# One piece in four of an up projection multiplied in fp32 without splitting it

### What does this kernel compute?

```python
def _conv_ffn(h, w_up, conv_w, conv_b, w_down):
    u, gv = jnp.split(h @ w_up, 2, axis=-1)
    u = conv_w[0] * _shift_prev(u) + conv_w[1] * u + conv_w[2] * _shift_next(u) + conv_b
    return (jax.nn.silu(u) * gv) @ w_down

def _trunk(x, c, P):
    ...
        h = _rmsnorm(x, ng[2]) * (1 + sc_f) + sh_f
        f = _conv_ffn(h, P['ffn_up'][l], P['ffn_conv_w'][l], P['ffn_conv_b'][l], P['ffn_down'][l])
        x = x + g_f * _rmsnorm(f, ng[3])
```

### What was edited?

In each group of the last up projection the fourth piece (`whole`) is no longer split. TensorE waits for its load and multiplies the raw fp32 piece by the unsplit fp32 rows `ho`, with 2 products of 512 columns in place of 6. ScalarE and VectorE skip such a piece. The split buffers are dealt out in turn to the pieces that are split, so from here on a piece may get another buffer. The load that reuses a whole piece's buffer waits for TensorE's use of it.

```diff
+def whole(n):
+
+    return P_UP1 <= n < P_DOWN1 and (n - P_UP1) % 4 == 3
+
+def highs(n):
+
+    return sum(1 for m in range(n + 1) if not whole(m))
...
-        piece_part = [(2, 3, 0)[(n - P_RWO) % 3] if n in scan_pieces else n % NSPLIT for n in range(NPIECE)]
-        part_before = [max((m for m in range(n) if piece_part[m] == piece_part[n]), default=None) for n in range(NPIECE)]
+        piece_part = [(2, 3, 0)[(n - P_RWO) % 3] if n in scan_pieces else (highs(n) - 1) % NSPLIT for n in range(NPIECE)]
+        part_before = [max((m for m in range(n) if piece_part[m] == piece_part[n] and not whole(m)), default=None) for n in range(NPIECE)]
+        arrival = lambda n: (piece_in[raw_slot[n]], 16 * (raw_turn[n] + (raw_slot[n] < BATCH)))
...
-                        wait_lows(sp, raw_before(n))
+                        if whole(raw_before(n)):
+                            sp.wait_ge(w_used, raw_before(n) + 1)
+                        else:
+                            wait_lows(sp, raw_before(n))
...
+                    if whole(n):
+                        pe.wait_ge(*arrival(n))
+                        for y_ in range(2):
+                            k, o = 2 * x + y_, y_ * BANK
+                            last = mm(ps[0:NT, 2 + j % 4, :], ho[:, k, :], raw_slots[raw_slot[n]][:, o:o + BANK], start=False,
+                                      stop=(k == KT - 1))
+                        last.then_inc(w_used, 1)
+                        continue
...
             def high(n):
 
-                act.wait_ge(piece_in[raw_slot[n]], 16 * (raw_turn[n] + (raw_slot[n] < BATCH)))
+                if whole(n):
+                    return
+                act.wait_ge(*arrival(n))
...
-                if on_vector(n):
-                    dve.wait_ge(w_hi, n + 1)
+                if on_vector(n) and not whole(n):
+                    dve.wait_ge(w_hi, highs(n))
```

More of the change, by code:

```diff
@@ L165, in on_vector @@
     return n < P_KV or n >= P_UP1 or n % 2 == 1
+def whole(n):
+    return P_UP1 <= n < P_DOWN1 and (n - P_UP1) % 4 == 3
+def highs(n):
+    return sum(1 for m in range(n + 1) if not whole(m))
 def lows(n):
-    return sum(1 for m in range(n + 1) if on_vector(m) == on_vector(n))
+    return sum(1 for m in range(n + 1) if on_vector(m) == on_vector(n) and not whole(m))
 MORE_FROM = P_Q + 6
```

### What does the profiler show before the change?

How to read it: one execution, slowest core, us unless ns; L and a number is a source line. 1 busy time by engine, 2 the same in 40 slices (tenths; PEclk the granted TensorE clock), 3 DMA queues, 4 the chain that set the end, 5 groups by cost and what they waited for, 6 DMA issues and landing times.

```text
span 913.5 us, 23057 instructions; the slowest of 8 cores (901.0 to 913.5 us)
## 1 busy us (share of the span) xinstructions
PE 789.0 (86%) x10022; PEld 611.6 (67%) x10022; DVE 519.6 (57%) x970; ACT 450.9 (49%) x826; POOL 125.0 (14%) x179
## 2 busy tenths in 40 slices
PE   3999987767888788887898899999999858988896
PEld 1699975545566555655577899999887735755453
DVE  0387845434344443534255777777444664689995
ACT  1555442334354334433435655555435645588874
POOL 0000003331423324141000000000001341100000
PEclk9999999788797797888999999999999978999998
DMA  8997441553435344342342456556664552389960
GB/s 271 336 326 239 129 137 59 187 182 112 152 106 195 100 163 146 137 164 90 131 140 72 139 185 185 185 184 186 186 196 151 183 184 70 138 260 314 312 219 12
DMA packets 37828, 156.71 MB, mean 172 GB/s; under 512 B 4448, under 2 KB 6304, under 8 KB 31200
## 3 DMA queue, kind: packets, MB, share of 16 engines
q1 hardware_dynamic: 37728, 155.24, 51.7%
HBM read 154.80 MB, written 0.26 MB: 170 GB/s over the span
## 4 chain that ended last, share of the span: by engine, by line
PE 39%; ACT 8%; DVE 8%; issue 2%; POOLq 0%; POOL 0%; ACTq 0%; DVEq 0%
PE ps L1109 6%; PE ps L1150 5%; PE ps L1151 5%; PE ps L1152 5%; PE ps L1214 4%; ACT split_w L1301 3%; PE ps L1283 3%; PE ps L966 2%; DVE split_w L1705 2%; PE ps L609 1%; ACT squares L1535 1%; ACT conv L1672 1%; PE ps L1245 1%; PE ps L872 1%; DVE h_lo L2062 1%
## 5 line engine op out<-in xcount | busy, mean ns | idle before, releaser
L1705 DVE TENSOR_TENSOR split_w<-raw_w,split_w 128x1024 fp32r<-128x1024 f32 x143 | 175.2, 1238 | 56.5 <-ACT split_w L1301 55.9
L1301 ACT ACTIVATE split_w<-raw_w 128x1024 fp32r<-128x1024 f32 x149 | 155.5, 1053 | 50.1 <-PE ps L1109 30.8
L1150 PE MATMUL ps<-h_hi,split_w 128*128 128x256 f32 x352 | 99.9, 284 | 1.4 <-DVE h_lo L2062 1.3
L1151 PE MATMUL ps<-h_lo,split_w 128*128 128x256 f32 x352 | 99.6, 283 | 0.0
L1152 PE MATMUL ps<-h_hi,split_w 128*128 128x256 f32 x352 | 99.6, 283 | 0.0
L1150 PEld LDWEIGHTS ps<-h_hi,split_w 128*128 128x128 f32 x352 | 67.6, 192 | 1.9 <-DVE h_lo L2062 1.0
L1152 PEld LDWEIGHTS ps<-h_hi,split_w 128*128 128x128 f32 x352 | 67.6, 192 | 0.0
L1151 PEld LDWEIGHTS ps<-h_lo,split_w 128*128 128x128 f32 x352 | 67.6, 192 | 0.0
L1283 PE MATMUL ps<-split_w,ho_hi 128*66 128x512 f32 x176 | 55.8, 398 | 8.8 <-DVE split_w L1705 8.4
L609 PE MATMUL ps<-late_unit,csil 128*32 128x256 f32 x640 | 56.2, 482 | 6.9 <-DVE k_all L1832 3.7
L1313 ACT ACTIVATE unit_row<-ps 128x256 f32<-128x256 f32 x48 | 18.2, 380 | 83.1 <-PE ps L609 72.4
(11 more groups left out here) (308 smaller groups left out, 1678.3 us busy)
## 6 DMA issues: line engine op xcount, KB each, us to landing
late_unit<-in_ada_w SPq DMA_DIRECT2D x40, 1024.0 KB, 5.1
raw_w<-in_up SPq DMA_DIRECT2D x68, 512.0 KB, 3.9
raw_w<-in_down SPq DMA_DIRECT2D x36, 512.0 KB, 4.0
raw_w<-in_proj_w SPq DMA_DIRECT2D x24, 512.0 KB, 11.0
first_unit<-in_ada_w SPq DMA_DIRECT2D x8, 1024.0 KB, 18.9
more_w<-in_up SPq DMA_DIRECT2D x9, 512.0 KB, 5.7
raw_w<-in_rw_o SPq DMA_DIRECT2D x8, 512.0 KB, 3.6
raw_w<-in_at_q SPq DMA_DIRECT2D x6, 512.0 KB, 4.5
```

The costliest lines, as they stand in the source:

```text
L1150: mm(bank(up_bank(t, x)), wh[:, o:o + P], h_hi[:, k], start=(k == 0), stop=False)
L1151: mm(bank(up_bank(t, x)), wh[:, o:o + P], h_lo[:, k], start=False, stop=False)
L1301: A(split_w[:, piece_part[n], 0], raw_slots[raw_slot[n]], ACT.Copy).then_inc(w_hi, 1)
L1705: V.tensor_tensor(split_w[:, piece_part[n], 1], raw_slots[raw_slot[n]], split_w[:, piece_part[n], 0].bitcast(F32), ALU.subtract).then_inc( ...
```

### What were the times without the change?

| | |
|---|---|
| Time, median of 3 | 913.25 us |
| Profiled execution | 915.29 us, span of its slowest core 913.5 us (cores 901.0 to 913.5) |
| TensorE busy | 789.0 us (86%) |
| VectorE busy | 519.6 us (57%) |
| ScalarE busy | 450.9 us (49%) |
| DMA | 156.71 MB, mean 172 GB/s |
| Last up projection | products start from 798.0 to 871.6 us |
| Granted TensorE clock, 798 to 900 us | 1.00 (0.79 from 900 to 913 us) |

### What was expected?

TensorE was taken to stall on VectorE's subtraction, then to set the pace: 9.9 us of stalls less 4.4 for longer products and 0.9 staying leaves 4.6 us, perhaps 1 more; predicted 908.0 us, between 904.5 and 912.5.

### Did it help?

Change in run time: -0.59%.

The kernel takes 907.0 us, the median of 12 runs, beside 914.06 us for the kernel before (12 runs). The ratio is 0.9941, with a 95% interval of 0.9917 to 0.9965, so it is 0.6% faster, about 5.4 us.

A forecast was written before the change was run, and what follows sets the result against it.

The forecast's parts named there:

- TensorE stood still for a subtraction: Last up projection: TensorE waits for VectorE to write the next piece's low half, 8.4 us of stalls in the stretch.
- would set the pace afterwards: Last up projection after the change: TensorE sets the pace, at 6.2 us a group where it was 6.80.
- one loop of copy, taps, gate and subtraction: Last up projection: one copy (1.06 us) and one subtraction (1.22 us) fewer, earlier buffer reuse; loop below 6.2 us a group.
- What the longer products give back: Unsplit fp32 products on TensorE: 0.90 us each, a whole piece 1.80 us instead of 1.40; 11 x 0.4 = 4.4 us.
- The first stall: TensorE's first, longer stall in the last up projection: about 0.9 us of it stays.
- the start of the down projection: Where the down projection begins: perhaps 1 us more saved, since VectorE gets there less late.
- The sum: Last up projection: 9.9 us of stalls can go, 4.4 come back, about 0.9 stays; 4.6 us saved, perhaps 1 more.
- The way to the other side: Four-pass products lower the granted clock; at 0.85 a group takes 7.3 us, kernel about 919; slower by over 0.5%: 0.08.

### Why the prediction held, and which of its steps were off

**The main cause.** The kernel is faster because two loops of waits, each 6.80 us or close to it per group of four weight pieces, are both opened at once, and TensorE, which needs 6.14 us, sets the pace instead. One loop runs through TensorE and a split buffer that is copied into again. The other runs through VectorE, which had four subtractions, the taps and the gate to do in each group. With the whole piece's copy and subtraction left out but the split buffers dealt out as before, a group still took 6.80 us and the kernel 1.0002 times as long as before (0.9951 to 1.0053). With the buffers dealt out as in the change but the copy and an operation of VectorE in the subtraction's place kept, a group took 6.69 us and the kernel 1.0009 times as long (0.9956 to 1.0061). With both, it is 6.14 us and 0.9941 (0.9917 to 0.9965). The ends of the intervals overlap, so it is the lengths that settle it: from the first product of the up projection to the last 114 products of the down projection (the stage in what follows) it is 80.8 to 80.9 us before, 81.1 to 81.2 with the work alone left out (on its six cores at a granted clock of 1.00), 79.6 with the buffers alone, and 74.2 to 74.3 with both.

**That TensorE stood still for a subtraction, and would set the pace afterwards: right.** Its idle time released by the subtraction fell from 8.4 to 0.9 us in the stage, and the chain that ended last now stays on TensorE there.

**That one copy and one subtraction taken out, and the later reuse of buffers, shorten one loop of copy, taps, gate and subtraction: half the picture.** The prediction put both into one loop. They act on two different ones, which were tied within about 0.1 us, and either alone buys at most 0.11 of the 0.66 us a group. The copy taken out was on neither loop: before, ScalarE had waited 11.2 us for TensorE ahead of one row of copies alone. That what is left would come out below 6.2 us was said without a sum, and held narrowly: with six fp32r products in place of the two fp32 ones, a third loop, from the transposes through taps, SiLU, gate and subtraction back to the transposes, measured 6.05 us.

**What the longer products give back: too dear.** The prediction priced an fp32 product of 512 columns at 0.90 us, so that a whole piece would take 0.40 us more than a split one, 4.4 us in 11 groups. Among the other products it takes 1.72 us against 1.40, so 0.32 more and 11 x 0.32 = 3.5 us. The 0.90 was the busy time of four such products, 3.6 us, divided by four, and that counts the modelled end of the last record, which overhangs. The trace of the kernel before had the right price in the same eight records (duration, first and last start):

```profile
L1167 PE MATMUL ps<-x_tok,own_ct x8: 592/592/592, 706.6 to 709.6; 128*66 128x512 f32 x8
```

Seven distances in 3.00 us (706.63 to 709.63) are 0.43 us a record, 0.86 us a product. The page "FP8 and Floating Point Precision" of the Trainium skill, section "TensorE Precision Notes", says that true fp32 takes four passes through the array. In the trace after the change one of these products takes 1.72 / 2 = 0.86 us, 3.7 times the 0.23 us between fp32r products of the same width, which agrees nearly if an fp32r product is taken as one pass.

**And most of that price was hidden.** With six fp32r products from a fixed tile in the whole piece's place, which leaves the piece's values out, a group fell only from 6.14 to 6.05 us, as the subtraction ends last again. The fp32 products cost the stage 1.1 us, not 3.5 (74.3 us against 73.2).

**The first stall, and the start of the down projection: about right.** The prediction left 0.9 us of TensorE's first stall, which is 2.09 us before, and hoped for 1 us more at the end, both without a sum. The stall is 0.89 us. From the last but one transposes to the last 114 products of the down projection it is 9.20 us after (861.48 to 870.68) and 9.96 before (868.81 to 878.77), 0.8 us less.

**The sum.** The prediction had 4.6 us, and perhaps 1 more, for 908.0 us. The stage is 6.5 us shorter in the trace: 8 x 0.66 = 5.3 us in the steady groups, 0.4 in what is ahead of them, 0.8 at the end. With 3.5 us for the products in place of 4.4, the prediction's own sum with the 1 us at the end comes to 6.5 us too. The measured ratio makes 5.4 us, with an interval of 3.2 to 7.6 us that holds both. The sum counted how long TensorE stood still, and didn't depend on how many loops made it wait; so its nearness says nothing for the one loop, and that the same edit also opened the loop that the prediction didn't have was luck.

**The way to the other side: not seen.** The prediction's main risk was that the fp32 products would lower the granted clock over the stage. After the change it is 1.00 on all eight cores from 800 to 870 us, as before.

### What carries over to other kernels?

A chain of waits shows one loop, the one that ended last by a few hundredths of a microsecond; an engine whose timeline has no gap over the same period is a second one, and nothing is gained until both are opened. When a change frees work and also moves buffers, undo each alone: here the work alone shortened nothing and the buffers alone 1.2 us of the stage, where both took 6.5. A dearer instruction on an engine that is waiting costs only what goes beyond the next loop, so look for that loop's length before adding up durations. Price such an instruction by the distance between starts, not by busy time, where the records overlap.

### What was not expected of the hardware?

In the run with the work left out and the buffers as before, two cores of a die went through this stage at a granted clock of 0.81, the others at 1.00. It isn't a mean of the clock's two levels, which stand as 1.00 and 0.50 in the traces. It is one stretch in the trace's record of the clock, from 750.6 to 892.5 us on core 2 and from 750.3 to 892.8 us on core 3, and no other core of any trace here has that value. Windows of core 2 and then of core 0, on the same die (length, busy time of TensorE, its weight loads, VectorE, ScalarE and GpSimd, then the granted clock, DMA share and GB/s):

```profile
720.00:740.00 20.00, 12.28 (x44) 7.01 (x45) 9.07 (x10) 9.25 (x26) 5.45 (x3) 0.70 0.53 157
...
800.00:820.00 20.00, 19.64 (x73) 10.08 (x73) 14.39 (x29) 12.33 (x20) 0.00 (x0) 0.81 0.91 267
```

```profile
720.00:740.00 20.00, 14.18 (x48) 7.72 (x47) 12.87 (x9) 6.03 (x7) 8.22 (x4) 0.73 0.51 189
...
760.00:780.00 20.00, 18.25 (x111) 13.35 (x111) 11.12 (x11) 10.62 (x16) 5.52 (x5) 1.00 0.45 158
```

Both fell to 0.50 and rose again more than once between 710 and 760 us, with TensorE busy for 12 to 14 of 20 us in the window shown. Core 0 rose to 1.00 each time; core 2 went to 0.81 at 731 us, rose to no more than that afterwards, and stayed there though TensorE was busy nearly all the time from 760 us on. From 830 to 860 us core 2's TensorE was busy for all 30 us, and a group took 7.11 us there, more than the 6.80 us of the loop. Why these two cores rose to 0.81 and not to 1.00 stays open.

The loads were nearer to their limit than sixteen buffers suggested. A window of the kernel after, in the same columns:

```profile
820.00:850.00 30.00, 30.00 (x129) 15.84 (x128) 25.47 (x49) 21.62 (x35) 0.00 (x0) 1.00 1.00 329
```

The DMA share is 1.00 at 329 GB/s, where it was 0.91 to 0.99 at 292 to 317 GB/s from 820 to 860 us before, and still nothing in the stage waited for a load. Four pieces of 512 KB in 6.14 us would be 341 GB/s, so by this estimate the loads came a little slower than they were used, and those already in the buffers made up for it. Whether a stage much faster than this one would, no run shows.
